# A two-layer transformer on eight cores: value product with the exponentials as weights, decays computed on ScalarE, recurrence sums on VectorE, weight loads reordered

## The edit

In attention the exponentials (128 keys x 128 queries) are the weights and the values are the moving data, with a 129th column of ones that yields the sum: four matmuls of 129 columns take the place of two of 512. The output then has queries on partitions, is divided there by a reciprocal of 4 numbers per partition, and is turned back by four transposes per half head. Half of the value evacuations go to VectorE. ScalarE computes the decay tiles as exp(-t x rate) instead of loading them. In the first mixer all four blocks' third projections run first, then the second, then the first, with four buffers. In the recurrence ScalarE copies the projection out of PSUM, the next projection is made one block further ahead, VectorE makes the two closing operations that GpSimd made, and GpSimd the small cuts and state copies. In the feed-forward the four modulation tiles come before the third piece of the gate and up weights. The expert loads have other places in the slots, 12 rather than 16 half casts run before attention, and the output weights are loaded between casts. The final norm has 8 row buffers, and VectorE does all of its scaling.

```diff
-                mm(banks[2 * hh][:], vt[kt][:, h * 128:(h + 1) * 128], pT[g % 4][:], start=(kt == 0), stop=(kt == NKT - 1))
-                mm(banks[2 * hh + 1][:], ones_bf[:], pT[g % 4][:], start=(kt == 0), stop=(kt == NKT - 1)).then_inc(*P.up(("pv", g)))
+                for q in range(4):
+                    ins = mm(half_out(hh)[q // 2][:, q % 2, :], pT[g % 4][:, q * 128:(q + 1) * 128], vt[:, 8 * kt + h, :],
+                             start=(kt == 0 and q % 2 == 0), stop=(kt == NKT - 1 and q % 2 == 1))
+                ins.then_inc(*P.up(("pv", g)))
+                if kt == 3 and g > NKT:
+                    turn(*divmod(g // NKT - 1, 2))
...
+            def turn(h, hh):
+                pe.wait_ge(*V.at(("ot", h, hh)))
+                for q in range(4):
+                    ins = nc.tensor.transpose(banks[2 * hh][:].bitcast(BF16)[:, q * 128:(q + 1) * 128],
+                                              ot[hh][:, q * 128:(q + 1) * 128], identa[:])
...
-                    nc.vector.reciprocal(rec[hh][:], banks[2 * hh + 1][:]).then_inc(*V.up(("rec", h, hh)))
+                    for b, out in enumerate(half_out(hh)):
+                        nc.vector.reciprocal(rec[hh][:, 2 * b:2 * b + 2].unsqueeze(2), out[:, :, 128:129]).then_inc(*V.up(("rec", h, hh)))
...
+            def decay(c):
...
+                op(dec[c % 2][:], rates[:], AF.Exp, scale=field("tneg")[:, c:c + 1]).then_inc(*A.up(("dec", c)))
...
-            if c >= 2:
-                sp.wait_ge(*V.at(("hft", c - 2, 1)))
-            dma(dec[c % 2][:], dv[:, c, :]).then_inc(*dec_in[c % 2].up(c, 16))
...
-                    if n == 1 and j < 7:
-                        project_x(j + 1)
+                    if n == 1:
+                        pe.wait_ge(*A.at(("U4", min(j + 1, 7))))
...
+                            modulate(L, g, banks[0][:, 4 * i:4 * i + 4], ("mods", j))
                 if j < 7:
                     project_gate(j + 1)
+                if j < 6:
+                    project_x(j + 2)
...
-            nc.gpsimd.tensor_tensor(hd[0][:], hd[0][:], hd[1][:], ALU.add).then_inc(*G.up(("hsum", j)))
...
-            nc.gpsimd.tensor_tensor(ym[4 + j][:], hd[0][:], gelu_of(j), ALU.mult).then_inc(*G.up(("yb", j)))
...
+                tt(hd[0][:], hd[0][:], hd[1][:], ALU.add).then_inc(*V.up(("hsum", j)))
...
+                tt(ym[4 + j][:], hd[0][:], gelu_of(j), ALU.mult).then_inc(*V.up(("yb", j)))
...
         for p in range(3):
+            if p == 2:
+                out += [("mod", 1, 4 + 4 * tag[1] + g) for g in range(4)]
             out += [(tag, "g", p), (tag, "u", p)]
-        return out + [("mod", 1, 4 + 4 * tag[1] + g) for g in range(4)] + [(tag, "d", g) for g in range(4)]
+        return out + [(tag, "d", g) for g in range(4)]
...
-LOADS = ((2, 16384, 18432, 3), (2, 18432, 20480, 4), (2, 20480, 22528, 5), (3, 22528, 24576, 6), (3, 24576, 26624, 7),
-         (3, 26624, 28672, 8), (3, 28672, 30720, 9), (3, 30720, 32768, 10), (3, 32768, 33792, 11))
+LOADS = ((2, 16384, 18432, 3), (2, 18432, 20480, 4), (2, 20480, 22528, 6), (3, 22528, 24576, 7), (3, 24576, 26624, 8),
+         (3, 26624, 28672, 10), (3, 28672, 30720, 11), (3, 30720, 32768, 12), (3, 32768, 33792, 14))
...
-    yo = [sb(f"yo{i}", [128, D]) for i in range(4)]
+    yo = [sb(f"yo{i}", [128, D]) for i in range(8)]
```

More of the change, by code:

```diff
@@ L116, in ring_plan @@
     names = [("mod", 0, g) for g in range(4)]
-    names += [("inA", p) for p in range(3)]
+    names += [("inA", p) for p in (2, 1, 0)]
     for g in range(4):
@@ L191, in program @@
     zin_d = din("zin", [33, T])
-    decay_d = din("decay", [T, 512])
+    rates_d = din("rates", [128, 512])
     ckv_out_d = dout("ckv_out", [256, T])
@@ L259, in program @@
     U3 = [sb(f"U3_{i}", [128, T + 2]) for i in range(2)]
-    tx = [sb(f"tx{i}", [128, T]) for i in range(2)]
-    cva = [sb(f"cva{i}", [128, T]) for i in range(2)]
+    nt0_at = place[0]
+    tx = [sb(f"tx{j}", [128, T]) for j in range(4)]
+    cva = [sb(f"cva{j}", [128, T]) for j in range(4)]
+    place[0] = nt0_at
     nt0 = [sb(f"nt0_{n}", [128, 512]) for n in range(16)]
@@ L342, in program @@
     place[0] = l1base
-    vt = [sb(f"v{kt}", [128, 1024], BF16) for kt in range(NKT)]
+    vt = sb("v", [128, NKT * 8, 129], BF16)
     beside = place[0]
@@ L353, in program @@
     pT = [sb(f"pT{i}", [128, 512], BF16) for i in range(4)]
-    rec = [sb(f"rec{i}", [128, 512]) for i in range(2)]
+    rec = [sb(f"rec{i}", [128, 4]) for i in range(2)]
+    ot = [sb(f"ot{i}", [128, 512], BF16) for i in range(2)]
+    identa = sb("identa", [128, 128], BF16)
     experts_b = (nc.sbuf_usable_end - 2 * EWN) // 32 * 32
@@ L453, in program @@
     lru_st, kr_st, ckv_st = sem("lru_stored"), sem("krope_stored"), sem("ckv_stored")
-    y_st = [sem(f"y_stored{i}") for i in range(4)]
+    y_st = sem("y_stored")
     def ring_ap(name, k, n):
@@ L507, in mix_a @@
             after(pe, P, "n0a")
[L508 to L516, removed]
+            for p in (2, 1, 0):
+                pe.wait_ge(*ring_in(("inA", p)))
+                for j in range(4):
+                    if p == 1:
+                        pe.wait_ge(*A.at(("tx", j, 1)))
+                    elif p == 0:
+                        pe.wait_ge(*V.at(("U", j, 1)))
+                    proj(ring_ap(("inA", p), 8, 512), j * 128, 128, banks[2 * j:2 * j + 2], ("mixA", 3 * j + p))
                 P.mark(("used", ("inA", p)))
@@ L595, in unit @@
             for p, n in enumerate((512, 512, 384)):
+                if p == 2:
+                    pe.wait_ge(*V.at(("up", tag, 6, 1)))
+                    for g in range(4):
+                        modulate(1, 4 + 4 * tag[1] + g, banks[3][:, 4 * g:4 * g + 4], ("modf", tag[1]))
                 pe.wait_ge(*ring_in((tag, "g", p)))
@@ L1205, in hyena_conv @@
             layer_out(1, hid1)
+            for c in range(2):
+                decay(c)
             gate_out(1)
@@ L1217, in hyena_conv @@
                     op(hfab[k][:], hft[n % 2][k][:], AF.Abs).then_inc(*A.up(("hfab", n - 4, k)))
+                if n < 10:
+                    decay(n - 2)
                 if n in (6, 8, 10):
@@ L1435, in mix_a, with taps @@
             dve.wait_ge(*G.at("U3"))
-            for j in range(4):
-                u, cv = U3[j % 2], cva[j % 2]
+            def taps(j):
+                u, cv = U3[j % 2], cva[j]
                 for hh in range(2):
@@ L1455, in mix_a @@
                     dve.wait_ge(*P.at(("mixA", 3 * j, hh)))
-                    tt(ym[j][:, HS[hh]], banks[(6 * j + hh) % 8][:], cv[:, HS[hh]], ALU.mult).then_inc(*V.up(("ym", j, hh)))
+                    tt(ym[j][:, HS[hh]], banks[2 * j + hh][:], cva[j][:, HS[hh]], ALU.mult).then_inc(*V.up(("ym", j, hh)))
+            for j in range(4):
+                taps(j)
+                if j >= 2:
+                    gated(j - 2)
+            gated(2)
+            gated(3)
             end("mixA")
@@ L1483, in mix_b, with clip @@
+            def clip(j, d):
+                dve.wait_ge(*A.at(("a2", j, d)))
+                em = a2[j % 2][d]
+                ts(em[:], em[:], 1.0, None, ALU.min).then_inc(*V.up(("a2c", j, d)))
+            for k in (1, 2, 3):
+                tap(0, k)
+            edges(0)
             for j in range(8):
                 ea, em = av[j % 2], a2[j % 2]
[L1485 to L1488, removed]
-                    stt(thi[d][:], thi[d][:], 1.0, xc[j % 2][:], ALU.add, ALU.mult).then_inc(*V.up(("q", j, d)))
@@ L1490, in mix_b @@
-                if j < 7:
-                    taps(j + 1)
-                for d in range(2):
-                    dve.wait_ge(*A.at(("a2", j, d)))
-                    ts(em[d][:], em[d][:], 1.0, None, ALU.min).then_inc(*V.up(("a2c", j, d)))
                 dve.wait_ge(*P.at(("mods", j)))
@@ L1498, in mix_b @@
                 V.mark(("taken", j))
+                if j < 7:
+                    tap(j + 1, 1)
+                for d in range(2):
+                    dve.wait_ge(*A.at(("th", j, 2 + d)))
+                    stt(thi[d][:], thi[d][:], 1.0, xc[j % 2][:], ALU.add, ALU.mult).then_inc(*V.up(("q", j, d)))
+                clip(j, 0)
+                if j < 7:
+                    tap(j + 1, 2)
+                clip(j, 1)
+                if j < 7:
+                    tap(j + 1, 3)
+                    edges(j + 1)
                 for d in range(2):
@@ L1689, in attention @@
             after(dve, V, "hspec")
+            for n in range(1, 2 * NKT, 2):
+                dve.wait_ge(*P.at(("vt", n)))
+                nc.vector.tensor_copy(v_heads(n), banks[n % 8][:].rearrange("p (h n) -> p h n", h=4)).then_inc(*V.up(("vt", n)))
             dve.wait_ge(*rope_in.at("all"))
@@ L1923, in unit @@
             for p, (o, n) in enumerate(((0, 512), (512, 512), (1024, 384))):
+                if p == 2:
+                    for g in range(4):
+                        load_mod(1, 4 + 4 * tag[1] + g)
                 load((tag, "g", p), wview(W, wg, 0, 8, c0 + o, n), 8, n)
```

(35 more changed lines are left out.)

215 lines of the change are left out of this document (105 added, 110 removed).

## The computation

```python
def attend(q, k, v):
    ...
        s = jnp.einsum('bqhd,bkhd->bhqk', qi, k).astype(F32) * scale
        p = jax.nn.softmax(s, axis=-1)
        return jnp.einsum('bhqk,bkhd->bqhd', p.astype(v.dtype), v)
...
def hyena_filter(L, w1, b1, w2, b2, w3):
    ...
    hf = hid @ w3.astype(F32)
    deltas = jnp.linspace(min_decay, max_decay, HY_W, dtype=F32)
    decay = jnp.exp(-t * jnp.abs(deltas))
    h_fwd = hf[:, :HY_W] * decay
    h_bwd = hf[:, HY_W:] * decay
...
def moe_swiglu(h, w_router, b_router, e_gate, e_up, e_down):
    ...
    top_p, top_i = lax.top_k(probs, TOP_K)
    ...
    act = jax.nn.silu(hg) * hu * gates[..., None].astype(ht.dtype)
    out = jnp.einsum('tef,efd->td', act, e_down)
```

## Where the time went without the edit

| | before |
|---|---|
| median of the runs | 1818.64 us (1806.72 to 1959.3) |
| profiled execution | 1830.49 us, span 1829.4 us on core 5 |
| spans of the cores | 1767.8 to 1829.4 us |
| PE busy | 1351.2 us (74%) |
| DVE busy | 657.5 us (36%) |
| ACT busy | 629.6 us (34%) |
| POOL busy | 251.1 us (14%) |
| chain that ended last | PE 60%, DMA 17%, DVE 9%, ACT 6%, issue 5% |
| granted TensorE clock, core 5 | 0.876 |

### Its profile

One profiled execution on the slowest core, in us unless ns is written; L12 is line 12 of the kernel. 1 busy time (PEld: TensorE's weight loads), 2 busy tenths in 40 slices (PEclk: granted clock), 3 DMA queues, 4 the chain that ended last, 5 costly groups with the idle time before them and its releaser, 6 DMA issues.

```text
span 1829.4 us, 19263 instructions; the slowest of 8 cores (1767.8 to 1829.4 us)
## 1 busy us (share of the span) xinstructions
PE 1351.2 (74%) x6903; PEld 613.2 (34%) x6903; DVE 657.5 (36%) x855; ACT 629.6 (34%) x919; POOL 251.1 (14%) x300
## 2 busy tenths in 40 slices
PE   2665553869899974657989999893578888887570
PEld 1222221324444431223433444432244444443230
DVE  2346888332221235544423445325111111111016
ACT  3218777141011164422136665413122222211113
POOL 1001222000000002000010000001422232222015
PEclk9977776889999886868999999996799999998795
DMA  9926543414844657999999998350878897789717
GB/s 197 154 50 111 93 81 57 75 31 76 134 76 89 99 101 134 146 125 138 218 111 104 100 107 94 96 118 30 221 183 202 200 229 175 179 191 237 158 47 275
DMA packets 62092, 239.71 MB, mean 131 GB/s; under 512 B 19043, under 2 KB 19171, under 8 KB 50896
## 3 DMA queue, kind: packets, MB, share of 16 engines
q0 software_dynamic: 36880, 154.98, 54.3%
q1 hardware_dynamic: 25120, 83.51, 16.0%
HBM read 706.05 MB, written 62.17 MB: 420 GB/s over the span
## 4 chain that ended last, share of the span: by engine, by line
PE 60%; DMA 17%; DVE 9%; ACT 6%; issue 5%; POOL 1%; another core or an unknown queue 0%; DVEq 0%; SPq 0%; ACTq 0%; POOLq 0%
PE pair L482 43%; DMA experts_b<-l_experts,ixi 7%; PE pair L961 4%; DMA dec<-decay 3%; PE pair L827 2%; DMA experts_a<-l_experts,ixi 2%; PE pair L843 2%; PE pair L844 2%; PE pair L828 2%; DMA ring<-l_w_in 2%; DVE xc L1477 2%; DMA x<-x 1%; PE pair L860 1%; ACT hT L1312 1%; ACT a L1097 1%
## 5 line engine op out<-in xcount | busy, mean ns | idle before, releaser
L482 PE MATMUL pair<-h,ring 128*128 128x512 bf16 (+1 forms) x1456 | 355.7, 409 | 53.9 <-DVE ymix L1456 17.6
L482 PEld LDWEIGHTS pair<-h,ring 128*128 128x128 bf16 (+1 forms) x1456 | 151.3, 105 | 256.9 <-issue 112.0
L482 PE MATMUL pair<-experts_b,hT 128*128 128x512 bf16 (+1 forms) x576 | 129.5, 381 | 59.1 <-DMA experts_b<-l_experts,ixi 38.7
L1829 DVE TENSOR_TENSOR actr<-sge,pair 128x512 bf16<-128x512 f32 (+1 forms) x72 | 46.3, 644 | 323.8 <-PE pair L482 303.5
L482 PE MATMUL pair<-experts_a,hT 128*128 128x512 bf16 (+1 forms) x576 | 123.3, 368 | 29.6 <-ACT hT L1312 17.1
L1251 ACT ACTIVATE pT<-pair 128x512 bf16<-128x512 f32 x192 | 114.4, 597 | 64.4 <-PE pair L828 64.4
L1319 ACT ACTIVATE sge<-pair 128x512 f32<-128x512 f32 (+1 forms) x72 | 40.5, 563 | 278.2 <-PE pair L482 278.2
L482 PE MATMUL pair<-ymix,ring 128*128 128x512 bf16 x384 | 90.7, 388 | 20.8 <-DVE ymix L1521 20.8
L1525 DVE SCALAR_TENSOR_TENSOR x<-pair,mod,x 128x512 f32<-128x512 f32 x64 | 48.1, 751 | 153.2 <-PE pair L482 151.2
L482 PEld LDWEIGHTS pair<-experts_b,hT 128*128 128x128 bf16 x576 | 56.8, 102 | 123.4 <-issue 77.1
L482 PE MATMUL pair<-actt,ring 128*128 128x512 bf16 x352 | 83.2, 395 | 8.7 <-DMA ring<-l_ffn_down 8.7
(11 more groups left out here) (294 smaller groups left out, 1933.8 us busy)
## 6 DMA issues: line engine op xcount, KB each, us to landing
ring<-l_w_mod POOLq DMA_DIRECT2D x24, 1024.0 KB, 13.4
experts_bf<-l_experts POOLq DMA_DIRECT2D x16, 1024.0 KB, 91.6
experts_bf<-l_experts POOLq DMA_DIRECT2D x8, 2048.0 KB, 104.4
experts_a<-l_experts POOLq DMA_DIRECT2D x32, 512.0 KB, 11.8
experts_a<-experts_bf SPq DMA_DIRECT2D x32, 512.0 KB, 11.4
y_sorted<-yrow SPq DMA_DIRECT2D x24, 512.0 KB, 6.4
experts_b<-experts_bf SPq DMA_DIRECT2D x24, 512.0 KB, 11.1
experts_b<-l_experts POOLq DMA_DIRECT2D x24, 512.0 KB, 10.6
```

The lines of the kernel that those rows point to most:

```text
L482: ins = mm(out, lhsT, rhs, start=(i == 0), stop=(i == len(pairs) - 1))
L1829: tt(actr[s % 2][:, p * 512:p * 512 + n], sge[t % 3][:, 0:n], banks[2 * (t % 2) + 1][:, 0:n], ALU.mult).then_inc(*V.up(("act", s, p)))
```

## Timing with the edit

New time over old: 0.937, so faster.

The changed kernel took 1701.41 us (median of four runs, 1696.9 to 1707.56) against 1818.64 us for the kernel before (median of three, 1806.72 to 1819.79): an estimated ratio of 0.937, 95% interval 0.932 to 0.942 (the two medians alone give 0.936). The profiled execution had a span of 1703.9 us, again set by core 5.

A forecast was written before the change was run, and what follows sets the result against it. The prediction read the chain as three fifths TensorE and a sixth DMA, pricing each part in its own stage: 38 + 38 + 12 + 25 + 14 + 3 + 8 = 138 us gained, less 13 for crowding, giving 1694 us, range 1660 to 1745.

The forecast's parts named there:

- Attention: Attention's 192 key steps: four 129-column matmuls at about 0.23 us replace two at 0.45 us; less transposes, 38 us gained.
- The decay tables: Filter stage: chain waits of 18.6 and 31.3 us for decay table loads go, 50 us, of which 38 us was taken.
- The modulation tiles: Feed-forward: the 7.3 us down-weight load, once per half, goes with the modulation columns moved forward; 12 us gained.
- The experts: Expert stage: the spread expert loads move the same bytes; 3 us gained.
- The recurrence: Recurrence: the projection leaves the chain, a block falls from 23.6 us to about 20 us, bound by ScalarE; 25 us gained.
- The first mixer: First mixer: four outputs in flight instead of one; about 14 us gained.
- Final norm and crowding: Final norm: 8 us gained with no buffer reused; 13 us lost to casts and first expert loads crowding into shorter stages.

## Afterwards

### Why the prediction held in total and missed in its steps

The kernel was forecast at 1694 us within 1660 to 1745, and took 1701.4 us, 0.937 of the kernel before. Four stages carry the gain, and three of them are shown by undoing one part each: the four narrow matmuls in attention (31.4 of the 31.7 us that the stage lost; with the old product alone the kernel took 1726.1 us), the spread of the expert loads (22.1 of 28.5 us in the median of the cores; with the old places alone it took 1730.3 us), and the recurrence's projection moved out from between the gates (21.6 of 27.3 us; with it back inside, 1719.1 us). The fourth, the first mixer, lost 27.5 us and was read from the two traces, not tried alone. These four are the main cause; a fifth part, the modulation tiles, works against them.

- **Attention: right, slightly too large.** The step said that two matmuls of 0.225 us give way to four of 0.055, which makes 42 us, less the turning back: 38. Measured 31.7 in the median of the cores and 26.1 on core 5. The four matmuls take 0.22 us in the trace, 0.23 was forecast. What was not counted: TensorE had no gap in 50 us with the old product and 1.5 us without work in 50 us with the new one. Over the stage of that core its waits are mainly for ScalarE to hand over the next head's queries and keys (1.5 and 1.3 us) and for VectorE (1.4 + 1.4 us); for an exponential it waited 0.3 us, as ScalarE's 0.597 us stay shorter than the new key step of 0.65 us. On core 5 TensorE also stood still once for 3.3 us, for nothing that the profile shows, and then had the lower clock level for some 6 us. The division is shorter too (3.35 us of reciprocal per half head became two of 0.15 us), but TensorE, busy for 60.00 of 60 us before, had not waited for it. The Trainium skill, "TensorE: Matmul & The Clock Gate", section "Back-to-back issue gap", gives about 81 ns for a pair of load and matmul of 128 columns and 131 ns for one of 512. By these figures, an estimate, a key step would have grown by 4 x 81 - 2 x 131 = 62 ns, 12 us in all. The trace disagrees on both (0.055 and 0.216 to 0.225 us), the measurement decides, and the stage shrank. The same page, section "Architectural detail: the array is 16x 32x32, not 1x 128x128", says that weight loads are pulled ahead of matmuls in flight; the trace agrees, with 28.1 us of weight loads under 48.5 us of matmuls in a window of 50 us.
- **The decay tables: the step that failed.** It took two pieces of the chain, 18.6 and 31.3 us of "DMA dec", for waits, and forecast 38 us. The stage lost 7.0 us. A piece of the chain is the time back to the start of what released the instruction; the engines were working through blocks of the convolution under most of it. What counts is the idle time that the load ended, and the timeline of VectorE in the kernel before has it in brackets:

```profile
765.11 1.29 DVE L1637 TENSOR_TENSOR hft<-pair,dec 128x512 f32<-128x512 f32 x2 [3.32 <-DMA dec<-decay]
...
787.86 1.29 DVE L1637 TENSOR_TENSOR hft<-pair,dec 128x512 f32<-128x512 f32 x2 [6.81 <-DMA dec<-decay]
...
798.48 1.29 DVE L1637 TENSOR_TENSOR hft<-pair,dec 128x512 f32<-128x512 f32 x2 [2.87 <-DMA dec<-decay]
```

  That is 13.0 us. About half of it went back: VectorE's waits for ScalarE's products in this stage rose from 29.3 + 5.2 to 34.7 + 7.0 us on core 5, as ScalarE now has the exponentials in its row, and they stand on the chain of the kernel after:

```profile
690.30 1.33 ACT dec L1230 x2
...
704.03 0.71 ACT dec L1230
...
713.63 0.71 ACT dec L1230
...
722.48 0.71 ACT dec L1230
```

  With the table loaded again, and the spectrum tables between its pieces as before, the stage took 5.1 us longer, not 35.
- **The modulation tiles: wrong in sign.** The step said that the 7.3 us wait for the down weights, once per half of the feed-forward, goes, and put 12 us on it, where TensorE's idle time in both halves together was 8.7 us. It went, and a larger one came in front of the third up tile: 23.2 us of TensorE idle on core 5. The four tiles are 1 MB each, take 10.4 us to land (median) and are used up in 3.3 us together, so the third gate and up tiles come too late; behind the last piece they travel under work. With the old order alone the two stages took 320.4 us against 332.4 and the kernel 1694.9 us, 6.5 less.
- **The experts: right that no byte is saved, wrong that little follows.** The forecast took the same bytes for nearly the same time, 3 us less; the stage lost 28.5 us in the median of the cores and 39.1 on core 5. On core 5 TensorE's waits for expert DMA fell from 38.7 + 12.4 + 4.8 + 2.1 = 58.0 us to 17.0 + 8.5 + 1.4 + 0.4 = 27.3 us. Those left are on core 5 alone (the other seven cores' stages are 407.3 to 408.1 us long); I read them as the slot whose expert is not the planned one, 17.0 + 7.3 us of them. So the limit was not the bytes: with the loads in new places the same bytes passed at 200 GB/s instead of 183 on core 5, and without a wait on six others. What made TensorE wait was late checks of whether the expert is the planned one: with the loads of their queue in an unbroken block, up to 16 of 72 checks took over 10 us to land, 12.8 at most on a core without an unplanned slot; with the spread loads none took over 9.3 us. With SyncE's loads in the old order instead, the stage took 407.9 us, the same as with the new order.
- **The recurrence: right.** The step took the next block's projection off the chain. Forecast 25 us, with ScalarE binding at about 20 us a block; measured 27.3 us, 19.2 us a block, ScalarE busy for 131.2 of 134.5 us. With the projection back between the gates a block took 22.3 us, 3.1 of them ScalarE's wait for the second pair of gates.
- **The first mixer: right in direction, half the size.** The step kept four outputs in flight instead of one. Forecast 14 us, measured 27.5. On core 5 four waits of 4.4 us for VectorE and one of 1.8 us for a weight tile went, and so did what had been left out, the clock: behind each wait of 4.4 us the first ten to twelve matmuls took 0.43 us each (1.2 GHz) and the rest 0.22, on average 0.27 at a mean granted clock of 0.80; without the waits they took 0.225, 9.8 us less over 224 of them. This is read from the two traces; no run undid it alone.
- **Final norm and crowding.** 8 us forecast, 4.7 to 6.4 measured. The 13 us allowed for casts and loads crowding into shorter stages did not show: routing took 127.6 us against 129.0, and the spectrum stretch got 6 us shorter. No run tried either alone.

That the total fell close to its forecast is luck. In the median of the cores, misses of +31 (filter), +16 (feed-forward) and +6 us (attention) met misses of -26 (experts), -14 (first mixer) and -19 us (crowding, and the spectrum stretch with it). On core 5, which sets the kernel's time, they were +32, +23 and +12 against -36, -12 and -18 us, and so all but cancelled: 125 us forecast, 125.5 between the two profiled executions.

### What to carry to other kernels

A piece of the chain that names a DMA is an upper bound; the idle time in front of the waiting instruction, engine by engine, is nearer to the price, and here it was 13 us against 50, with 5 to 7 us really gained. In a ring of weight tiles, a tile that is used up in a moment belongs behind the long consumers, and a check that must land on time should not follow an unbroken block of loads on its queue. When softmax weights are the stationary operand, 129 columns of values and ones do the work of two matmuls of 512, as long as the exponential is still shorter than what remains.

### What the runs showed of the hardware

- Loading 128 columns of weights for every 129-column matmul cost nothing extra: four such pairs took 0.22 us at a granted clock of 1.00, about the time of one matmul of 512 columns.
- In the first mixer before, TensorE stood still for 4.4 us after every 13 us of matmuls, and the mean granted clock in those 13 us was 0.80: 0.43 us a matmul at first, at 1.2 GHz, then 0.22 us at 2.4 GHz. The same matmuls without the pauses took 0.225 us: ending 19.4 us of waits gave 9.8 us more through the clock.
- The DMA engines' share of work was 0.79 in the expert stage before and 0.88 after, for the same bytes in 39 us less (core 5): the 0.79 was not the limit, though TensorE waited 58.0 us for expert weights under it.
- With nine loads of 256 or 512 KB in an unbroken block on their queue, indirect DMAs of the same queue took up to 12.8 us from issue to landing; with gaps between the loads and the same bytes, 9.3 us.
